# Sample probabilities and meta columns turned by VectorE instead of TensorE, and ScalarE's last head taken out of its loop

**Profiler page.** The page is one execution under the profiler, slowest core; times in us unless marked ns, Lnnn a source line. Parts: engine busy times, 40 slices in busy tenths (PEclk is TensorE's granted clock), DMA queues, the critical chain, the costliest instruction groups (busy, mean ns, idle before and its releaser), DMA issues.

```text
span 1144.2 us, 20261 instructions
## 1 busy us (share of the span) xinstructions
PE 1123.5 (98%) x6953; PEld 1001.7 (88%) x6953; DVE 760.1 (66%) x1369; ACT 581.9 (51%) x965; POOL 87.8 (8%) x91
## 2 busy tenths in 40 slices
PE   9999999999999999999989999999899999999997
PEld 8999999999999999999979999887788888888872
DVE  3336455566555665546666856667799999999955
ACT  3233344434434343443466634204688888888852
POOL 0000000000000000000000000012122222222113
PEclk9999999999999999999999999999999999999999
DMA  6937245372463735526324346625899999999916
GB/s 210 174 81 145 85 82 146 90 124 89 96 136 91 117 100 98 136 76 115 120 75 110 90 120 209 238 78 186 290 373 367 364 353 371 396 381 382 363 39 269
DMA packets 250457, 210.66 MB, mean 184 GB/s; under 512 B 108700, under 2 KB 213533, under 8 KB 250400
## 3 DMA queue, kind: packets, MB, share of 16 engines
q1 hardware_dynamic: 233080, 190.85, 55.8%
q0 software_dynamic: 9344, 11.03, 2.8%
q10 hardware_dynamic: 7976, 8.01, 2.0%
HBM read 200.19 MB, written 32.71 MB: 204 GB/s over the span
## 4 chain that ended last, share of the span: by engine, by line
PE 92%; DVE 3%; DMA 1%; ACT 1%; issue 1%; DVEq 1%; ACTq 0%; POOL 0%; SPq 0%; POOLq 0%
PE bank_u L380 14%; PE bank_u L381 13%; PE bank_u L382 13%; PE banks L1579 5%; PE banks L1580 5%; PE banks L1581 5%; PE bank_u L398 3%; PE bank_u L400 3%; PE bank_u L399 3%; PE banks L1604 2%; PE banks L1603 2%; PE banks L1602 2%; PE banks L1569 2%; PE bank_s L480 2%; PE banks L1176 2%; PE banks L1179 2%
## 5 line engine op out<-in xcount | busy, mean ns | idle before, releaser
L380 PE MATMUL bank_u<-x_hi,w_hi 128*128 128x320 f32 (+2 forms) x1024 | 323.7, 316 | 0.4 <-DVE x_lo L776 0.4
L381 PE MATMUL bank_u<-x_lo,w_hi 128*128 128x320 f32 (+2 forms) x1024 | 318.4, 311 | 0.0
L382 PE MATMUL bank_u<-x_hi,w_lo 128*128 128x320 f32 (+2 forms) x1024 | 317.7, 310 | 0.0
L380 PEld LDWEIGHTS bank_u<-x_hi,w_hi 128*128 128x128 f32 x1024 | 192.6, 188 | 11.3 <-issue 9.9
L382 PEld LDWEIGHTS bank_u<-x_hi,w_lo 128*128 128x128 f32 x1024 | 193.0, 188 | 0.0
L381 PEld LDWEIGHTS bank_u<-x_lo,w_hi 128*128 128x128 f32 x1024 | 192.9, 188 | 0.0
L771 DVE TENSOR_TENSOR w_lo<-w_raw,w_hi 128x1024 fp32r<-128x1024 f32 x80 | 97.8, 1222 | 82.1 <-ACT w_hi L563 81.4
L1579 PE MATMUL banks<-w_hi_space,xT_hi 128*128 128x512 f32 x256 | 102.9, 402 | 0.0
L1580 PE MATMUL banks<-w_lo_space,xT_hi 128*128 128x512 f32 x256 | 100.3, 392 | 0.0
L1581 PE MATMUL banks<-w_hi_space,xT_lo 128*128 128x512 f32 x256 | 100.1, 391 | 0.0
L563 ACT CAST w_hi<-w_raw 128x1024 fp32r<-128x1024 f32 x80 | 83.5, 1043 | 29.8 <-PE bank_u L382 22.8
(11 more groups left out here) (303 smaller groups left out, 2146.0 us busy)
## 6 DMA issues: line engine op xcount, KB each, us to landing
w_raw<-in_w_in SPq DMA_DIRECT2D x64, 512.0 KB, 4.4
first_up<-in_w_gate_up SPq DMA_DIRECT2D x64, 512.0 KB, 9.0
second_up<-in_w_gate_up SPq DMA_DIRECT2D x64, 512.0 KB, 9.3
first_down<-in_w_down SPq DMA_DIRECT2D x32, 512.0 KB, 8.1
second_down<-in_w_down SPq DMA_DIRECT2D x32, 512.0 KB, 8.0
k_cache<-in_cache_k SPq DMA_DIRECT2D x32, 272.0 KB, 6.9
v_cache<-in_cache_v SPq DMA_DIRECT2D x16, 512.0 KB
w_raw<-in_w_branch SPq DMA_DIRECT2D x16, 512.0 KB, 4.4
```

The source lines that it names most:

```text
L380: pe.matmul(out, w_hi[:, u % 2, k, :], x_hi[:, k, cols], start=(k == 0), stop=False)
L381: pe.matmul(out, w_hi[:, u % 2, k, :], x_lo[:, k, cols], start=False, stop=False)
L382: last = pe.matmul(out, w_lo[:, u % 2, k, :], x_hi[:, k, cols], start=False, stop=(k == KT - 1))
```

**Timings so far.**

| | before |
|---|---|
| time, median of 3 (lowest to highest) | 1146.34 us (1145.8 to 1147.99) |
| the profiled execution: time, span | 1146.09 us, 1144.2 us |
| TensorE busy | 1123.5 us (98%) |
| VectorE busy | 760.1 us (66%) |
| ScalarE busy | 581.9 us (51%) |
| chain that ended last | PE 92%, DVE 3%, DMA 1%, ACT 1%, issue 1%, DVEq 1% |
| granted TensorE clock | 0.996 of full speed |

**Computes.**

```python
def diff_attention(q, k, v, q_chunk, k_chunk, lam, lam_init, subln_g):
    s = jnp.einsum('bqhmd,bkhmd->bhmqk', q, k).astype(jnp.float32) * (D_QK ** -0.5)
    mask = k_chunk[None, :] <= q_chunk[:, None]
    p = jax.nn.softmax(jnp.where(mask, s, -jnp.inf), axis=-1)
    a = p[:, :, 0] - lam * p[:, :, 1]
    o = jnp.einsum('bhqk,bkhd->bqhd', a.astype(v.dtype), v).astype(jnp.float32)
    o = o * lax.rsqrt(jnp.mean(o * o, axis=-1, keepdims=True) + RMS_EPS) * subln_g * (1.0 - lam_init)
    return o.astype(v.dtype)

def conv_branch(h, bg, cg, u_prev, w):
    u = cg * h
    u_hist = jnp.concatenate([u_prev.astype(u.dtype), u], axis=1)
    return bg * causal_conv3(u_hist, w), u_hist[:, -(CONV_W - 1):]
```

**Change tried.**

- The sample's probabilities (128 rows, 2 groups, 4 blocks of 128 columns) were turned by eight TensorE transposes into two banks, copied out by VectorE and ScalarE. Now VectorE turns them itself from one buffer to the other, in sixteen transposes of 32 partitions by 256 columns, one for each pair of partition groups.
- The 32 meta columns of each prompt map were turned by a TensorE transpose beside those of the other columns. Now VectorE turns them, in four transposes of 32x32 behind the map's last operation.
- ScalarE's body 7 stands outside its loop. In it the split of the conv output (`split_conv`) and the first half of a weight split come before the roots and the rows of v, instead of in body 8. VectorE does its half of `split_conv` before the weight split, and `turn_last` after it.
- Banks and semaphores are counted anew for that; two store semaphores become one.

```diff
-        meta_T = [bank_t[0:32, 384:512]] * (QB - 1) + [bank_s[0][0:32, 768:896]]
...
-        def turns(eng, body, second_branch):
+        def turns(eng, body, second_branch, apart=0):
             body(0, True, False)
             body(1, True, True)
-            with eng.Fori(2, HEADS) as i:
+            with eng.Fori(2, HEADS - apart) as i:
                 body(i, True, True)
+            if apart:
+                body(HEADS - 1, True, True)
             body(HEADS, False, True)
...
-            def sample_turn(i):
-
-                pe.wait_ge(s["r_free"], i)
-                for g, bank, full, free, n in ((0, bank_t, "t_full", "t_free", fill_t(i, T_SAMPLE)),
-                                               (1, bank_o, "o_full", "o_free", fill_o(i, O_TURN) + 1)):
-                    pe.wait_ge(exp_done[g], fill_s(i, 0) + 1)
-                    pe.wait_ge(s[free], n)
-                    for t in range(4):
-                        last = pe.transpose(bank[:, P * t:P * (t + 1)], prob[:, g, P * t:P * (t + 1)], ident)
-                    last.then_inc(s[full], 1)
-
             def sample_values(i):
 
                 pe.wait_ge(s["v_cache_in"], 48 * i)
-                pe.wait_ge(s["t_free"], fill_t(i, T_SAMPLE) + 1)
+                pe.wait_ge(s["prob_turned"], i)
+                pe.wait_ge(s["r_free"], i)
...
             def prompt_turn(i, b):
...
                 for t in range(b + 1):
                     last = pe.transpose(bank_t[:, P * t:P * (t + 1)], mix[:, b % 2, META + P * t:META + P * (t + 1)], ident)
-                pe.transpose(meta_T[b], mix[:, b % 2, 0:32], ident).then_inc(s["t_full"], 1)
+                last.then_inc(s["t_full"], 1)
...
-            def take_probT(i):
-                act.wait_ge(s["o_full"], fill_o(i, O_TURN) + 1)
-                act.copy(probT[:, 1, :], bank_o[:]).then_inc(s["o_free"], 1)
...
                 cols = slice(P * b, P * (b + 1))
-                act.copy(mixT_meta[0:32, cols], meta_T[b]).then_inc(s["t_free"], 1)
+                act.wait_ge(s["mix_meta_turned"], 4 * (i - 1) + b + 1)
+                act.copy(mixT_meta[0:32, cols], meta_turned[:, cols]).then_inc(s["t_free"], 1)
...
             def body(i, units, attend):
                 for u in range(NU):
                     if u + 1 < NU:
-                        split(i, u + 1)
+                        if units or u > 0:
+                            split(i, u + 1)
...
+                    if isinstance(i, int) and i == HEADS - 1 and u == NU - 1:
+                        split_conv()
+                        split(HEADS, 1)
...
                         if u == 0:
                             if not units:
-                                split_conv()
                                 open_gate(0, 0, 0)
...
-            turns(act, body, second_branch)
+            turns(act, body, second_branch, 1)
...
-            def take_probT(i):
-                v.wait_ge(s["t_full"], fill_t(i, T_SAMPLE) + 1)
-                v.tensor_copy(probT[:, 0, :], bank_t[:]).then_inc(s["t_free"], 1)
+            def turn_prob(i):
+                for g in range(2):
+                    v.wait_ge(exp_done[g], fill_s(i, 0) + 1)
+                for j in range(4):
+                    for x in range(4):
+                        last = v.transpose(probT[32 * x:32 * (x + 1)].rearrange("p g (t q) -> p g t q", q=P)[:, :, :, 32 * j:32 * (j + 1)],
+                                           prob[32 * j:32 * (j + 1), :, 0:4 * P].rearrange("p g (t k) -> p g t k", k=P)[:, :, :, 32 * x:32 * (x + 1)])
+                last.then_inc(s["prob_turned"], 1)
...
                 v.scalar_tensor_tensor(mix[:, b % 2, 0:w], prob[:, 1, 0:w], inv[:, 2:3], mix[:, b % 2, 0:w], ALU.mult, ALU.add).then_inc(s["mix_ready"], 1)
+                v.drain()
+                for a in range(4):
+                    last = v.transpose(meta_turned[:, P * b + 32 * a:P * b + 32 * (a + 1)], mix[32 * a:32 * (a + 1), b % 2, 0:32])
+                last.then_inc(s["mix_meta_turned"], 1)
...
             def body(i, units, attend):
                 for u in range(NU):
                     if not units and u == 0:
-                        turn_last()
+                        split_conv()
...
                         if u == 0:
                             if not units:
-                                split_conv()
+                                turn_last()
                             maximum(i, 0, 4 * P)
...
                         if u == 1:
-                            take_probT(i)
+                            turn_prob(i)
```

More of the change, by code:

```diff
@@ L131, in project_and_attend @@
         q_maps = sb("q_maps", [P, STREAMS, 32])
+        meta_turned = sb("meta_turned", [32, SEQ])
         k_blocks, v_rows = sb("k_blocks", [P, 21, 32]), sb("v_rows", [P, 6, P])
@@ L164, in project_and_attend @@
                  "max_ready0", "max_ready1", "exp_done0", "exp_done1", "scores0", "scores1", "mix_ready",
-                 "q_maps_ready", "out_turned", "k_stored", "v_stored", "last_stored",
-                 "yc_hi_done", "yc_lo_done", "first_hi_done", "first_lo_done", "ya_hi_done", "ya_lo_done", "normed", "gate_ready", "merged_done", "merged_hi", "merged_lo", "mix_meta_lo", "mix_meta_copied", "v_meta_done"]
+                 "q_maps_ready", "out_turned", "out_stored", "v_stored", "prob_turned",
+                 "yc_hi_done", "yc_lo_done", "first_hi_done", "first_lo_done", "ya_hi_done", "ya_lo_done", "normed", "gate_ready", "merged_done", "merged_hi", "merged_lo", "mix_meta_turned", "mix_meta_copied", "v_meta_done"]
         s = {n: sem("a_" + n) for n in names}
@@ L175, in project_and_attend @@
         exp_done = [s["exp_done0"], s["exp_done1"]]
-        fill_t = lambda i, n: 6 * i - 5 + n
-        fill_o = lambda i, n: 5 * i - 5 + n
+        fill_t = lambda i, n: 5 * i - 4 + n
+        fill_o = lambda i, n: 4 * i - 4 + n
         rows_t = lambda i: 0 if isinstance(i, int) and i == 0 else fill_t(i, T_ROWS)
         fill_s = lambda i, n: 5 * (i - 1) + n
-        T_SAMPLE, T_PROMPT, T_ROWS = 0, 1, 5
-        O_TURN, O_ROWS, O_SAMPLE, O_PROMPT, O_NORM = 0, 1, 2, 3, 4
-        def turns(eng, body, second_branch):
+        T_PROMPT, T_ROWS = 0, 4
+        O_ROWS, O_SAMPLE, O_PROMPT, O_NORM = 0, 1, 2, 3
+        def turns(eng, body, second_branch, apart=0):
             body(0, True, False)
             body(1, True, True)
-            with eng.Fori(2, HEADS) as i:
+            with eng.Fori(2, HEADS - apart) as i:
                 body(i, True, True)
+            if apart:
+                body(HEADS - 1, True, True)
             body(HEADS, False, True)
@@ L250, in store_k @@
                     part = slice(32 * a, 32 * (a + 1))
-                    sp.dma_start(prompt[META:META + SEQ, part].rearrange("(b r) c -> r b c", r=32), k_blocks[part, 0:16, :]).then_inc(s["k_stored"], 16)
-                    sp.dma_start(sample[:, part].rearrange("(b r) c -> r b c", r=32), k_blocks[part, 16:20, :]).then_inc(s["k_stored"], 16)
-                    sp.dma_start(prompt[0:META, part], k_blocks[32 * a:32 * a + META, 20, :]).then_inc(s["k_stored"], 16)
+                    sp.dma_start(prompt[META:META + SEQ, part].rearrange("(b r) c -> r b c", r=32), k_blocks[part, 0:16, :]).then_inc(s["out_stored"], 16)
+                    sp.dma_start(sample[:, part].rearrange("(b r) c -> r b c", r=32), k_blocks[part, 16:20, :]).then_inc(s["out_stored"], 16)
+                    sp.dma_start(prompt[0:META, part], k_blocks[32 * a:32 * a + META, 20, :]).then_inc(s["out_stored"], 16)
             def store_last():
@@ L259, in store_last @@
                     for rows, out in ((slice(32 * a, 32 * a + 2), prompt), (slice(32 * a + 2, 32 * a + 18), sample)):
-                        sp.dma_start(out.rearrange("r (k x) -> r k x", k=KT)[:, :, 32 * a:32 * (a + 1)], u_blocks[rows]).then_inc(s["last_stored"], 16)
+                        sp.dma_start(out.rearrange("r (k x) -> r k x", k=KT)[:, :, 32 * a:32 * (a + 1)], u_blocks[rows]).then_inc(s["out_stored"], 16)
             def body(i, units, attend):
@@ L311, in sync @@
                 sp.dma_start(keep["w_out_late"][k - 2], d["w_out"][0, P * k:P * (k + 1), :]).then_inc(keep["w_out_in"][k], 16)
-            sp.wait_ge(s["k_stored"], 192 * HEADS)
+            sp.wait_ge(s["out_stored"], 192 * HEADS + 128)
             sp.wait_ge(s["v_stored"], 48 * HEADS)
-            sp.wait_ge(s["last_stored"], 128)
         def gpsimd(g):
@@ L487, in prompt_turn @@
                 pe.wait_ge(s["t_free"], fill_t(i, T_PROMPT + b))
-                wait(pe, s["mix_meta_lo"], 4 * (i - 1) + b)
                 for t in range(b + 1):
                     last = pe.transpose(bank_t[:, P * t:P * (t + 1)], mix[:, b % 2, META + P * t:META + P * (t + 1)], ident)
-                pe.transpose(meta_T[b], mix[:, b % 2, 0:32], ident).then_inc(s["t_full"], 1)
+                last.then_inc(s["t_full"], 1)
             def prompt_values(i):
@@ L534, in body @@
                         if u == 1:
```

(12 more changed lines are left out.)

**Estimate beforehand.** TensorE was taken to bound the attention heads, with VectorE's added transposes delaying it: 7 x 3.4 = 24 us lost, 4 us gained by ScalarE's earlier split, so 1146.3 + 24 - 4 = 1166 us; predicted 1165 us, range 1155 to 1174.

**After the run.** New time over old: 1.0358, so slower.

The changed kernel takes 1187.83 us (median of 4 runs, 1184.63 to 1189.97) against 1146.92 us before (1145.8 to 1147.99): the ratio is 1.0358, with a 95% interval of 1.0341 to 1.0375. It is 41 us slower. Forecast was 1165 us, range 1155 to 1174: the direction holds, the size does not.

A forecast was written before the change was run, and what follows sets the result against it.

The forecast's parts named there:

- which engine limits, and where: Heads, fourth unit's start: TensorE bounds, but VectorE's 1.9 us lead is used up; unit 3.7 us later, not caught up.
- the length of the sixteen: VectorE's turning of the sample in each head: sixteen 256-column transposes at 0.36 us each, 5.8 us instead of 0.7.
- this case, 0.45 us each: Same sixteen VectorE transposes without the 0.08 us overlap taken off: kernel at 1175 us.
- Its strongest case for a faster kernel: Sixteen transposes on 32 partitions at about 0.15 us, 2.4 us in all: about 1138 us; chance of faster 0.09.
- the meta turns behind the map: VectorE, before the weight split: four small meta transposes behind the map add about 0.5 us.
- The sum for the fourth unit's start: VectorE's chain: 455.05 + 5.8 + 3.1 + 0.5 + 1.6 = 466.1, which is 3.7 us later than 462.36.
- the 0.3 us given back by three more meta transposes: TensorE, each head: three more meta transposes removed give back 0.3 us, leaving 3.4 us lost a head.
- ScalarE's part: Branch product: earlier split of the conv output removes TensorE's 3.8 us wait for x_lo, 4 us gained.
- loss and saving cancel in the eighth head: Eighth head, which has no conv taps in that unit: loss and saving were expected to cancel.

**Why the prediction was right in direction and wrong in size.**

**The main cause.** The sixteen VectorE transposes that turn the sample's probabilities take 7.2 us in every head, in a place where VectorE was only 1.9 us ahead of TensorE. In the head read above TensorE waits 4.2 us for them, and its fourth unit starts 5.9 us later. With that turning alone put back on TensorE the kernel took 1144.95 us against 1187.83. With one transpose of 128x1024 (1.25 us) in their place, which leaves out the exchange among partition groups, it took 1142.84 us. The length of the sixteen is the loss; with a short transpose in the same place of the order and with the same handshake the kernel was not slower than before (1146.82 us).

**Right: which engine limits, and where.** The prediction followed VectorE from the end of the conv taps over the turning, the maxima and the map to the weight split and the eviction that the fourth unit needs. It said that what VectorE loses there is not caught up. The trace of the changed kernel has just this: the loss stands at the fourth unit, and from there to the next head's scores the time was 52.05 us and is 52.19.

**The step that failed: the length of the sixteen.** The prediction took them for 5.8 us. One 128x256 transpose showed 0.45 us; from it 0.08 us was taken off, because other rows of VectorE overlap by that, which gave 0.36 us each. The new ones do not overlap: 7.18 us for sixteen is 0.449 us each, and a record is 0.436 us. That is 1.4 us a head too little, 10 us in all, the largest single part of what is missing. The prediction had named this case, 0.45 us each, with 1175 us, just above the end of its range at 1174 us. Its strongest case for a faster kernel, 0.15 us for a transpose on 32 partitions, is refuted: 32 partitions were as slow as 128.

The sum went up by 20 us (24 lost, 4 gained), and the profiled spans by 43.8. Of the 24 us between, about 10 are the length of the sixteen, 5 to 6 the meta turns and the step behind them, 3 what was not given back, 1 the first head's clock, and 4 the gain behind the heads that did not remain. Each is taken up below.

**Mis-sized: the meta turns behind the map.** The four small transposes that turn a map's 32 meta columns were put at 0.5 us, an estimate for which the prediction named no row. From the first memset behind the turning to the weight split the time was 3.11 us and is 4.25: 1.1 us, of which 0.84 us is the four small transposes and 0.19 us the drain. That is 0.6 us a head more. From the start of the weight split to the unit there were 1.77 us and not 1.6. The sum for the fourth unit's start, 3.7 us, thus measured 5.9 us (3.7 + 1.4 + 0.6 + 0.2).

**Wrong: the 0.3 us given back by three more meta transposes.** The prediction counted as gained what TensorE no longer turns behind the later maps. The weights for the seventh unit come behind the last map and its four small transposes. In the trace they are ready at 525.72, and TensorE starts at 525.78 after a gap of 0.16 us. With the meta turning on VectorE and the sample on TensorE a head was 0.03 us shorter, although 0.44 us had left TensorE. So a head loses 6.0 us where 3.4 were forecast. Seven heads make 42 us instead of 24. The first head lost 1.1 us more, because the low clock reached into its fourth unit (9.04 us instead of 7.3), which brings it to 43.4 us.

**Half right: ScalarE's part.** The earlier split of the conv output was to save TensorE its 3.8 us wait for x_lo at a branch product. That wait went, but 3.0 us of waiting for the first product's gated output came. Most of the 2.9 us gained up to the second product came from the first one, which before had run behind the wait, in part at the low clock (0.79 on average). With this part alone the kernel took 1144.36 us against 1146.82, 2.5 us instead of 4. The prediction also let loss and saving cancel in the eighth head. That is wrong: from its second product to its seventh the changed kernel took 2.4 us more (46.94 against 44.50), with waits of 0.6, 1.7 and 0.9 us. In the end nothing of the gain remained: the part behind the eighth head's sample scores took 564.6 us in both kernels.

**A tie that the prediction did not see.** After the 4.2 us wait TensorE's granted clock was 0.50, and the sample's values took 4.4 us instead of 2.4. This does not delay the fourth unit, since VectorE was ready for it only at 500.04 and TensorE's own slow work ended at 500.05. With 17 small matmuls that kept the clock up in the wait, the fourth unit came as late as in the changed kernel in all seven heads (17.8 us behind the second unit's end in the head shown, both times). The low clock costs where it reaches into the fourth unit, in the changed kernel in the first head alone: with the small matmuls that head took 77.64 us instead of 79.41. It is the reserve that is gone: with the meta turning taken off VectorE again, VectorE was through 1.1 us earlier in a head, and the kernel still took 1187.61 us, because TensorE's own work at half clock was then the later one. The Trainium skill, in "TensorE: Matmul & The Clock Gate", section "What's actually happening", says that the gate knows two states, 1.2 and 2.4 GHz, and that idling brings the lower one. The trace agrees: 0.50 after the wait and 1.00 again in the fourth unit.

**Open.** The kernel with 17 small matmuls took 1195.65 us, more than the changed one. In its trace two heads were 1.5 and 2.6 us longer because the low clock reached into the fourth unit, and the part behind the eighth head's scores was 2.3 us longer, 1.5 of them in the second branch product (8.81 against 7.27 us, granted clock 0.80). Less the 1.8 us gained in the first head this covers the 4.4 us between the two profiled spans. The medians lie 7.8 us apart, and why the clock fell where it did is open. Why successive 32x256 transposes do not overlap, as a 128x640 and a 128x32 one do by 0.08 us, is open too. Each of the sixteen writes another group of 32 partitions than the one before; an order that keeps the group was not run.

**What to carry to other kernels.**

Before work moves from a saturated engine to one that is 66% busy, ask how far that engine is ahead at the very place where the work will stand: here 1.9 us, and 7.2 us went in. In these traces a VectorE transpose is charged by the columns of the instruction, so one that fills 32 of 128 partitions costs four times as much per value and more (7.18 us against 1.25 for the same number of values). Four TensorE transposes of 128x128 took 0.44 us here, with a copy of 0.69 us on VectorE behind them, so in this kernel the exchange among partition groups belongs there. A wait of a few microseconds on TensorE can also take its clock (0.50 after 4.2 us here), which may cost little at first and then hide the gain of the next improvement.

**What the runs showed of the hardware.**

- A transpose on VectorE: 0.20 us for 32x32, 0.17 for 128x32, 0.436 for 32x256, 0.445 for 128x256, 0.84 for 128x640, 1.24 for 128x1024, 2.44 for 128x2176. The number of partitions made no difference at 256 columns. From 640 columns to 2176 a column adds 1.04 ns (1.60 us for 1536 columns).
- The Trainium skill, in "VectorE: DVE Perf Modes", section "The three transpose paths", says that VectorE turns 32x32 blocks only, each by itself, and lists TensorE and the DMA crossbar as the paths that turn a full 128x128. This is why sixteen instructions were needed here. The times of this case speak for TensorE: 7.18 us for the sixteen, against twice 0.44 us for its eight transposes.
- The clock's fall does not come at a fixed distance behind the idle time. Behind the wait of 4.2 us it was at 0.50 for the sample's values and back for the next unit in most heads; in the first head, and in single heads of two other kernels, the low clock reached into that unit, which took 9.04, 8.96, 8.79 and 9.89 us instead of 7.3. After a wait of 3.0 us in front of the second branch product the clock fell to 0.50 only when the product had run for 1.2 us; in the trace of the changed kernel it did not fall there at all.
